# Modulation sums of the MLA stages divided by half between VectorE and GpSimd

## What was changed

In an MLA stage VectorE adds half 0 of every k and GpSimd half 1 of every k. VectorE's additions for k = 2 to 7 are placed behind the first conversion of q, behind the first and third rotations, and in steps 2, 4 and 6 of attention. The turns in which SyncE issues the units are set anew. The split of the sum stands one output block earlier, and its sums on TensorE and the turning stand behind the second and fourth feature block of the last output products, as in the other stages, instead of behind the sixth and eighth.

```diff
--- before.py
+++ after.py
@@ -196,13 +196,15 @@
     return i if i < 4 else i + 2
 
 
-FIRST_DVE = {"mla": 2, "diff": 3}
+def by_vector(kind, k, half):
+
+    return half == 0 if kind == "mla" else k < 3 if kind == "diff" else False
 
 
 def mod_rows(kind):
 
     if kind == "mla":
-        turns = [1, 1, 4, 4, 6, 7, 8, 9, 10, 11] + 6 * [12]
+        turns = [t for pair in zip([1, 4, 6, 7, 8, 10, 11, 12], [1, 5, 6, 7, 8, 9, 10, 11]) for t in pair]
     elif kind == "diff":
         turns = [1, 1, 3, 3, 3, 3, 4, 5, 6, 7, 8, 8, 9, 10, 11, 12]
     else:
@@ -496,7 +498,7 @@
 
         def split_turn(st):
 
-            return 2 if st.kind == "mla" else 3
+            return 3
 
         def ready(g, c):
 
@@ -698,9 +700,10 @@
                 sub = st.args[0] + 1
                 pool.wait_ge(s["mod_sum"], sub)
                 pool.wait_ge(s["ax_ready"], sub)
-                for k in range(FIRST_DVE.get(st.kind, 0), DC):
+                for k in range(DC):
                     for half in range(2):
-                        modulate(sub, k, half)
+                        if not by_vector(st.kind, k, half):
+                            modulate(sub, k, half)
 
 
         @block.scalar
@@ -807,7 +810,7 @@
                 for c in range(DC):
                     if c == (2 if st.kind == "ln" else 4):
                         convert(g.b + g.n + 1)
-                    if st.kind == "ln" and c == (6 if before.kind == "mla" else 2):
+                    if st.kind == "ln" and c == 2:
                         act.wait_ge(s["mod_row"], n["mod_row"] + 1)
                         copy(mod_row[0:6, :], ps[0:6, 7, :]).then_inc(s["mod_turn"], 1)
                     act.wait_ge(s["z_ready"], n["z_ready"] + c + 1)
@@ -1493,7 +1496,7 @@
                         tt(mod_lo[:, :, :], mod_acc[:, :, :], mod_hi[st.kind][:, :, :].bitcast(F32), ALU.subtract).then_inc(s["mod_lo"], 2)
 
 
-            def attend(n, heads, scale, kind):
+            def attend(n, heads, scale, kind, between=lambda i: None):
                 maps = 2 if kind == "diff" else 1
                 full = kind == "xatt"
                 width = 512 if full else CW
@@ -1559,6 +1562,7 @@
                         maxima(i)
                     if 1 <= i <= heads:
                         normal(i - 1)
+                    between(i)
                     if i >= 4:
                         output(i - 4)
 
@@ -1592,13 +1596,11 @@
                 sub = st.args[0] + 1
                 convert(kv.b - 1)
                 modulate(sub, 0, 0)
-                modulate(sub, 0, 1)
                 carry(st)
                 latent_n(0, 0, 2)
                 latent_lo(0, 0, 2)
                 convert(kv.b)
                 modulate(sub, 1, 0)
-                modulate(sub, 1, 1)
                 convert(kv.b + 1)
                 latent_n(1, 2, 5)
                 latent_lo(1, 2, 5)
@@ -1610,14 +1612,17 @@
                     k = tt(KRz[r, i, :], rtmp[r, 0, 0, :], rtmp[r, 1, 0, :], ALU.add)
                 k.then_inc(s["kr_ready"], 1)
                 convert(q.b)
+                modulate(sub, 2, 0)
                 convert(q.b + 1)
                 dve.wait_ge(s["kr_ready"], n["kr_ready"] + 1)
                 for j in range(q.n):
                     convert(q.b + j + 2)
                     if j:
                         rotate(j - 1)
+                    if j in (1, 3):
+                        modulate(sub, 3 + j // 2, 0)
                 rotate(3)
-                attend(n, MLA_H, 192.0 ** -0.5, "mla")
+                attend(n, MLA_H, 192.0 ** -0.5, "mla", lambda i: modulate(sub, 4 + i // 2, 0) if i in (2, 4, 6) else None)
                 projected(st)
 
             def splits(g, st=None):
@@ -2138,7 +2143,7 @@
                                 m = three(ybank(g, c), (b + i) % RAW, h * HALF + c * P, P, x_hi[:, k, :], x_lo[:, k, :],
                                           False, i == 1 and h == 1, rest=True)
                         m.then_inc(products, 1)
-                        if c == (5 if st.kind == "mla" else 1) and after.kind == "ln":
+                        if c == 1 and after.kind == "ln":
                             pe.wait_ge(s["mod_lo"], after.n["mod_lo"] + 2)
                             for j in range(6):
                                 r = slice(j % 3 * 512, j % 3 * 512 + 512)
@@ -2146,7 +2151,7 @@
                                     m = pe.matmul(ps[0:6, 7, :], pick[:, 5 - j:11 - j], x[:, j // 3, r], start=j == 0 and x is not mod_lo,
                                                   stop=j == 5 and x is mod_lo)
                             m.then_inc(s["mod_row"], 1)
-                        if c == (7 if st.kind == "mla" else 3) and after.kind == "ln":
+                        if c == 3 and after.kind == "ln":
                             pe.wait_ge(s["mod_turn"], after.n["mod_turn"] + 1)
                             for j in range(4):
                                 m = pe.transpose(ps[:, 7, 8 * j:8 * j + 6], mod_row[0:6, j * P:j * P + P], ident[0:6, 0:6])
```

## The computation

```python
D_MODEL = 1024; SEQ = 256; DEPTH = 4; N_SUBLAYERS = 3; N_MOD = 3

def _sublayer(x, fn, mod_j, g, b, weight):
    shift, scale, gate = mod_j[:, 0, None, :], mod_j[:, 1, None, :], mod_j[:, 2, None, :]
    y = fn(x * (1 + scale) + shift)
    return _layernorm(DEEPNORM_ALPHA * x + weight * gate * y, g, b)

def _mla(h, positions, w_in, q_norm_g, kv_norm_g, w_q_up, w_kv_up, w_out):
    cq, ckv, k_rope = jnp.split(h @ w_in, [MLA_Q_RANK, MLA_Q_RANK + MLA_KV_RANK], axis=-1)
    q = (_rmsnorm(cq, q_norm_g) @ w_q_up).reshape(b, s, MLA_HEADS, 192)
    kv = (_rmsnorm(ckv, kv_norm_g) @ w_kv_up).reshape(b, s, MLA_HEADS, 256)
    ... rotation of the last 64 columns of q and of k_rope, causal softmax attention of 8 heads
    return o.reshape(b, s, MLA_HEADS * MLA_V_DIM) @ w_out
```

## Baseline

| | |
|---|---|
| median of three runs | 2950.79 us (2947.88 to 2958.03) |
| profiled execution, its time / its span | 2953.0 us / 2951.2 us |
| mean granted clock of TensorE | 0.949 |
| PE busy | 2703.1 us (92%) |
| VectorE busy | 1856.8 us (63%) |
| ScalarE busy | 1312.8 us (44%) |
| GpSimd busy | 1404.8 us (48%) |
| `whi<-raw`, ScalarE L717, mean | 1892 ns |
| `wlo<-raw,whi`, VectorE L1212, mean | 2530 ns |
| `mod_w<-mod_w,cond`, GpSimd L674, mean, three to a unit | 1039 ns |
| `mod_acc<-mod_acc,mod_w`, GpSimd L679, mean, three to a unit | 1781 ns |

### One profiled run, no edit

The page is one execution under the profiler, slowest core; times in us unless marked ns, Lnnn a source line. Parts: engine busy times, 40 slices in busy tenths (PEclk is TensorE's granted clock), DMA queues, the critical chain, the costliest instruction groups (busy, mean ns, idle before and its releaser), DMA issues.

```text
span 2951.2 us, 49872 instructions
## 1 busy us (share of the span) xinstructions
PE 2703.1 (92%) x20791; PEld 2595.9 (88%) x20791; DVE 1856.8 (63%) x2118; ACT 1312.8 (44%) x1534; POOL 1404.8 (48%) x1098
## 2 busy tenths in 40 slices
PE   3999889999977999999888999999879989889999
PEld 2998779999976899999885999999769989589998
DVE  6666765575676665765677665765766555674654
ACT  2444444354455544544455543544534434344442
POOL 0890849849545396693870198495470000000000
PEclk9999889999988999999988999999989989789999
DMA  7775548667654576675750576676645544133453
GB/s 281 250 256 185 183 155 271 236 216 264 211 199 165 181 258 238 213 257 200 257 180 8 183 266 242 209 265 217 193 134 197 184 141 151 50 128 130 157 182 117
DMA packets 357447, 576.24 MB, mean 195 GB/s; under 512 B 22271, under 2 KB 297914, under 8 KB 357178
## 3 DMA queue, kind: packets, MB, share of 16 engines
q1 hardware_dynamic: 357306, 574.29, 57.7%
HBM read 573.20 MB, written 1.05 MB: 195 GB/s over the span
## 4 chain that ended last, share of the span: by engine, by line
PE 75%; DVE 8%; POOL 7%; ACT 3%; issue 3%; DMA 2%; SPq 1%; POOLq 0%; DVEq 0%; ACTq 0%
PE ps L2005 63%; POOL mod_acc L679 4%; PE ps L2057 4%; POOL mod_w L674 2%; PE ps L2065 1%; DVE wlo L1212 1%; ACT whi L717 1%; DMA mod_w<-in_w_mod_dram 1%; PE ps L2573 1%; POOL pool_tick L665 1%; PE ps L2146 1%; PE ps L2187 1%; DVE z L1339 1%; DMA raw<-in_ffn_w_in_dram 1%; PE ps L2192 1%
## 5 line engine op out<-in xcount | busy, mean ns | idle before, releaser
L1212 DVE TENSOR_TENSOR wlo<-raw,whi 128x2048 fp32r<-128x2048 f32 x387 | 978.6, 2530 | 599.3 <-ACT whi L717 597.6
L2005 PE MATMUL ps<-H_hi,whi 128*128 128x256 f32 x3712 | 1061.4, 286 | 27.1 <-issue 8.7
L2005 PE MATMUL ps<-H_lo,whi 128*128 128x256 f32 x3712 | 1055.1, 284 | 0.0
L2005 PE MATMUL ps<-H_hi,wlo 128*128 128x256 f32 x3712 | 1054.9, 284 | 0.0
L717 ACT ACTIVATE whi<-raw 128x2048 fp32r<-128x2048 f32 (+1 forms) x402 | 760.1, 1892 | 655.6 <-DMA raw<-in_ffn_w_in_dram 277.3
L679 POOL TENSOR_TENSOR mod_acc<-mod_acc,mod_w 128x512 f32<-128x512 f32 x438 | 768.4, 1781 | 0.0
L2005 PEld LDWEIGHTS ps<-H_hi,whi 128*128 128x128 f32 x3712 | 718.1, 193 | 34.5 <-issue 21.6
L2005 PEld LDWEIGHTS ps<-H_lo,whi 128*128 128x128 f32 x3712 | 718.0, 193 | 1.2 <-issue 1.0
L2005 PEld LDWEIGHTS ps<-H_hi,wlo 128*128 128x128 f32 x3712 | 717.3, 193 | 0.0
L2005 PE MATMUL ps<-A_hi,whi 128*128 (+1 forms) x1944 | 557.6, 287 | 15.9 <-DVE wlo L1212 15.8
L2005 PE MATMUL ps<-A_hi,wlo 128*128 (+1 forms) x1944 | 554.1, 285 | 0.0
(11 more groups left out here) (388 smaller groups left out, 2862.1 us busy)
## 6 DMA issues: line engine op xcount, KB each, us to landing
raw<-in_ffn_w_in_dram SPq DMA_DIRECT2D x176, 1024.0 KB, 5.4
mod_w<-in_w_mod_dram SPq DMA_DIRECT2D x180, 768.0 KB, 5.2
raw<-in_ffn_w_out_dram SPq DMA_DIRECT2D x88, 1024.0 KB, 4.9
raw<-in_w_gate_up_dram SPq DMA_DIRECT2D x22, 1024.0 KB, 5.1
raw<-in_ssm_w_in_dram SPq DMA_DIRECT2D x20, 1024.0 KB, 6.7
raw<-in_w_in_dram SPq DMA_DIRECT2D x14, 1024.0 KB, 5.0
raw<-in_diff_w_in_dram SPq DMA_DIRECT2D x12, 1024.0 KB, 7.2
raw<-in_w_down_dram SPq DMA_DIRECT2D x11, 1024.0 KB, 4.9
```

What stands on the lines that cost most here:

```text
L1212: tt(wlo[b % RAW][:, r], raw[b % RAW][:, r], whi[b % RAW][:, r].bitcast(F32), ALU.subtract).then_inc(w_lo, 1)
L2005: m = pe.matmul(out, l, r, start=first and i == 0, stop=last and i == 2, skip_group_check=rest)
```

## A guess before measuring

It took VectorE to pace attention and late loads to starve TensorE before it: 16 and 5.4 us lost against 11 and 1 or 2 saved, 9 to 10 a stage, about 19 in two, giving 2970 us (2950 to 2988).

## Measured

The edit cost 1.0% of the run time.

The changed kernel takes 2980.14 us (median of 4 runs, 2976.10 to 2981.43) against 2950.06 us before: ratio 1.0104, 95% interval 1.0087 to 1.0121, slower by about 1%, or 30 us. The profiled execution took 2976.1 us with a span of 2974.3 us, 23.1 us more than the span of the profiled execution before.

A forecast was written before the change was run, and what follows sets the result against it.

The forecast's parts named there:

- The wait for the sums goes: In each MLA stage, TensorE's wait before the column sums, 11.2 us, should go; residual vectors no longer queued save 1 or 2.
- Unit loads hold back the output blocks: In SyncE's queue, unit loads waiting for additions delay the weights behind them, so attention starts some 16 us later.
- The third rotation: In the first MLA stage, after the second output block's landing, rounding and low part: about 351 instead of 334.6 us.
- Three additions inside attention: In attention, where VectorE is the pace, three additions of 1.8 us each add 5.4 us.
- The other outcome that was weighed: Transfers keep far enough ahead, only 5.4 us stay against 11.2, about 2937 us; faster by over 0.3% had chance 0.17.
- The sum: Over the two MLA stages: each loses about 9 to 10 us, together about 19, giving 2970 us, slower by 0.65%.
- the delay before attention: In each MLA stage, attention starts some 16 us later, with TensorE starved, behind the late second output block.
- the end of the stage: After attention in an MLA stage: 11 us saved from the wait, and 1 or 2 us from vectors of the residual.

## Afterwards

### Why the prediction was right in direction and too small in size

The change made the kernel 1.04% slower, 2980.14 us for 2950.06. **The main cause is the order of loads in SyncE's queue.** The modulation weights come in 16 units, one for each row block k and half. Each half has one buffer, so its next load waits for the addition before it, and the list of turns says behind which weight block SyncE issues each unit. With the new turns, the load of GpSimd's unit k = 5 stood ahead of the second output block and waited for GpSimd's addition of k = 4, which ended at 347.86 us; the block left at 348.25 instead of 321.54 us. VectorE splits that block before its third rotation of q, and attention needs the rotated q: it started 23.5 us later in the first MLA stage and 27.0 us later in the second. With only the list of load turns put back, and everything else as changed, the kernel took 2937.91 us against 2946.22 for the kernel before on the same chip (ratio 0.9974, 0.9956 to 0.9993). The same division of the additions between the engines is then slightly faster than before.

Point by point:

- *The wait for the sums goes, 11.2 us a stage, and 1 or 2 us with it.* Right, a little low: from the end of attention to the coefficients the first stage took 29.6 us instead of 44.2, 14.6 less. A part that was not counted is TensorE's clock. Before, TensorE did almost nothing from 388 to 398 us, and the twelve sum matmuls behind that gap ran at the lower level, 427 ns from start to start. After the change it came to them busy and they ran at full clock, 231 ns apart: 12 x 0.196 = 2.4 us a stage. The windows show the gap before (PEclk 0.76, then 0.55), and under them stand two of the twelve:

```profile
388.00:398.00 10.00, 0.09 (x1) 0.00 (x0) 6.22 (x3) 6.16 (x4) 3.66 (x3) 0.76 0.62 212
398.00:404.00 6.00, 5.95 (x19) 2.63 (x20) 4.43 (x10) 3.42 (x5) 0.00 (x0) 0.55 0.00 0
```

```profile
399.29 0.63 PE L2146 MATMUL ps<-mod_lo,pick 128*6 128x512 f32 x1
399.72 0.63 PE L2146 MATMUL ps<-mod_hi_att,pick 128*6 128x512 f32 x1
```

  After, at full clock:

```profile
410.00:416.00 6.00, 6.00 (x41) 4.34 (x40) 4.17 (x6) 3.86 (x6) 0.00 (x0) 1.00 1.03 392
```

```profile
411.07 0.40 PE L2151 MATMUL ps<-mod_hi_att,pick 128*6 128x512 f32 x1
411.30 0.39 PE L2151 MATMUL ps<-mod_lo,pick 128*6 128x512 f32 x1
```

  The columns are the window, its length, and the busy time of PE, PEld, DVE, ACT and POOL, then PEclk, DMA share and GB/s. The Trainium skill, "TensorE: Matmul & The Clock Gate", section "What's actually happening", names 1.2 and 2.4 GHz as the only two states, and says that activity releases the throttle. The trace agrees: 512 columns in 427 ns are 1.2 GHz, and 231 ns at a granted clock of 1.00 are close to 2.4 GHz.

- *Unit loads hold back the output blocks, and attention starts 16 us later.* Right as a mechanism, each step that it named at its place, with one step left out; mis-sized, with 23.5 us measured. The third rotation was put at 351 us and began at 358.92. Three terms were small. The last q block was held back as well, from 311.4 to 320.30 us, behind a load that waited for GpSimd's addition of k = 2 (ended 319.89); the sum had left this out, and VectorE's addition of k = 3 ended at 333.59 and not at 329.8 us. GpSimd needed 7.9 us, not 6, for the unit (339.93 to 347.86). And issue to use of a transfer took 6.3 us and not 5.2 (unit k = 4, 333.61 to 339.93), then 6.4 and not 5 us for the block (348.25 to ScalarE's rounding at 354.67). Together 3.8 + 1.9 + 1.1 + 1.4 = 8.2 us, against 7.9 us missing.

- *Three additions inside attention cost 5.4 us.* Near, and partly by luck: attention lasted 32.7 us instead of 26.2, 6.5 more. The three additions took 7.45 us, two of them 2.82 us and not 1.81. Against that, VectorE's scaling of `prob` in attention, whose instructions got longer wherever GpSimd's additions ran beside them, took 4.0 us less in all, with GpSimd at work for 11.9 us of attention and no longer for the whole of it; VectorE's idle time grew by 3.1 us. These are attention's windows with all engines, and with the scaling of `prob` alone, before:

```profile
341.02:367.68 26.66, 22.16 (x110) 17.72 (x111) 21.20 (x65) 13.87 (x49) 26.66 (x32) 0.84 0.54 186
```

```profile
341.02:367.68 26.66, 12.81 (x16) 0.84 0.54 186
```

  And after:

```profile
363.97:397.08 33.11, 24.47 (x112) 19.99 (x113) 24.51 (x68) 13.87 (x49) 11.94 (x14) 0.78 0.49 181
```

```profile
363.97:397.08 33.11, 8.80 (x16) 0.78 0.49 181
```

  The additions' price is not that of the work alone. With the old load turns and the three additions cut to 16 of 1536 columns the kernel took 2933.54 us, only 4.4 us below full additions, since VectorE then waited 8.8 us in the first stage for the units' transfers instead of 4.5.

- *The other outcome that was weighed: the transfers keep far enough ahead, nothing delays attention, and the kernel takes about 2937 us.* They did not with the new turns. With the old ones they did: attention started at 336.28 us, 74.2 us behind the third latent block (77.5 before). The kernel then took 2937.91 us, but that match is luck. The price was 13.8 us below the 2950.79 us of before, and the run lies 8.3 us below its own 2946.22; attention became 9.0 us longer there, not 5.4, and the rest of the stage 12.4 us shorter.

- *The sum.* 9 to 10 us a stage were forecast, 15.4 and 16.4 measured: 31.8 us for two stages, 30.1 us in the medians, and 2970 forecast for 2980.14. The term that was mis-sized is the delay before attention, put at 16 us and measured at 23.5 and 27.0; the end of the stage, which gained 14.6 us where 12 to 13 were forecast, hid a part of it.

The rival cause, VectorE's new work, has a share too, and the smaller one. With VectorE's additions of k = 1 to 7 cut to 16 columns, and all loads and waits kept, the kernel was still slower than before (2958.88 us, ratio 1.0042, 1.0024 to 1.0060), and attention still started 16.3 us later. From the ratio of 1.0104 the cut of that work takes off 0.6%, the old turns 1.3%. Together that is more than the whole loss, as the change also gains at the end of the stage, and as an addition that ends later releases its load later too, so the two causes share a part. The place of the sums, one output block ahead, decides nothing that these runs resolve: put back, with the old turns, it made 2941.47 us for 2937.91.

Left open: what the three additions inside attention cost with the new turns. No run takes only these away there, so the sums above for VectorE's work, scaling and idle time describe attention's 6.5 us and do not show what each would give back.

### What to carry to other kernels

A load that waits until a buffer is free blocks everything behind it in the queue that issues it: here a weight block left 26.7 us late. So when additions are dealt to other engines, the turns of their loads must be set anew against the slowest releaser: follow one chain (landing, addition, next issue) and see which urgent load stands behind it. Splitting by buffer, one engine to each, leaves each engine to wait for every transfer: GpSimd waited 43.4 us in seven waits in the first MLA stage, for its own units. Here the old list of turns, which left the last six units behind the last weight block, did better with the new division than the list made for it. And work moved off the end of a stage gave back more than its wait here, since TensorE had resumed at the lower clock behind that wait, 2.4 us a stage.

### What the runs showed of the hardware that was not expected

Twelve matmuls of 512 columns behind a 10 us gap ran 427 ns apart, and 231 ns apart when TensorE came to them busy. VectorE's addition of 128 x 1536, 1.81 us by its median, took 2.82 us in two of three cases inside attention, where GpSimd's additions ran beside its first 1.2 us. GpSimd's three additions to a unit took 3.77 us in some units of this stage and 5.76 us in others. VectorE's scaling of `prob`, 0.55 us for the two instructions of a head where GpSimd stood still, took 2.51 us beside a GpSimd addition that itself took 3.77 us.
